# A two-layer decoder trunk with a hierarchical expert mixer: another order of TensorE and VectorE where the expert slots begin, and one hold of the weight queue less

## The chip, the cores and the metric

The kernel runs on one core of a Trainium2 chip. Its engines are TensorE (PE; its weight loads are shown as PEld), VectorE (DVE), ScalarE (ACT), GpSimd (POOL) and SyncE (SP), which here only issues DMAs. The metric is the device time of one execution in microseconds (us), lower is better.

## What is computed

The reference computes two layers for 512 prompt tokens and 64 sample tokens of width 1024. Each layer has a mixer (projection, chunk mixing, differential attention with a paged cache, output projection) and then a hierarchical mixture of experts, on which the change bears:

```python
def hier_moe(x, g2, r_g, r_e, w_gate, w_up, w_down):
    h = rmsnorm(x, g2).reshape(b * t, d)
    pg = jax.nn.softmax((h @ r_g).astype(jnp.float32), axis=-1)
    gi = jnp.argmax(pg, axis=-1)
    gw = jnp.max(pg, axis=-1)
    le = (h @ r_e).astype(jnp.float32).reshape(-1, N_GROUPS, E_PER)
    le_sel = jnp.take_along_axis(le, gi[:, None, None], axis=1)[:, 0]
    tw, ti = lax.top_k(jax.nn.softmax(le_sel, axis=-1), TOP_K)
    ...
    hg = jnp.einsum('nd,edf->nef', h, w_gate)
    hu = jnp.einsum('nd,edf->nef', h, w_up)
    a = jax.nn.silu(hg) * hu * gates.astype(h.dtype)[..., None]
    return jnp.einsum('nef,efd->nd', a, w_down).reshape(b, t, d)
```

There are 4 groups of 4 experts, a token uses 2 experts of its best group, and everything is float32.

## The kernel before

The tokens are five tiles of 128 rows, four of the prompt (0 to 3) and one of the sample group (`TP` = 4). `SEQ` is the order in which tiles leave the mixer: 0, 1, 2, 4, 3.

**Expert slots.** Experts are sorted by how many tokens chose them. Thirteen slots of 128 rows (`SLOTS`) then run one after the other; a slot holds one expert's tokens or parts of two. For a slot, GpSimd gathers the token rows from `h_rows` in HBM (`hT<-h_rows,igat`, line 648), PE turns them (`turn_in`), VectorE moves the result to SBUF (line 2119), PE multiplies with gate and up (`up`, two halves) and with down (`down`), and GpSimd scatters the result into `y_rows` (line 656). Slot n's gather is issued while slot n-3 to n-2 runs.

**The entry of the slots.** A token's place in its slot is its rank among the tokens that chose the same expert. `chosen(t)` on VectorE writes the choice `M` of a tile, and `token_ranks` on PE counts ranks by small products of `M` with a triangle and ones. Tile 3 is the last. So that slot 0 need not wait for it, its rows are gathered from the four other tiles first (`gather_first`, line 632, `ws<-h_rows,ifirst`) by an index that `places`, `early_hot(0, "first")` and `first_index` make; `first_turn` turns them, without closing the sum in PSUM, and `first_late` adds tile 3's rows by a product of `hn2` with a one-hot matrix (`oS,qk`), once the last ranks are known (VectorE lines 1984 to 1986). `hn2` is the normed tile from ScalarE (line 1457), which also stores it to `h_rows` (`h_last`). `turned(3, (0,))` and `turned(3, (1,))` on VectorE move the two halves of the turned tile 3, which PE's `logits` read.

**Fillers.** `keep_busy(n)` multiplies the identity with itself n times into a PSUM bank that nobody reads (line 731). A float32 product stands in the trace as two rows.

**Weights.** An expert's weights are three pieces of 1 MB, loaded by SyncE in the order of `LOADS` into ten buffers: six of `ring`, and the buffers `kc`, `vc`, `v` and `kva`, idle by then. SyncE's queue issues them in order; each waits (`piece_used`) until PE has freed the buffer. Besides, piece 3 (the fourth, counted from 0) waits until the first slot's rows have landed, piece 4 until tile 3's store has, and piece 5 until the second slot's rows have:

```python
                    if i == N_DENSE + 3:
                        sp.wait_ge(*hs_in[0].at("hs", "m", 0))
                    if i == N_DENSE + 4:
                        sp.wait_ge(*h_last.at("h"))
                    if i == N_DENSE + 5:
                        sp.wait_ge(*hs_in[1].at("hs", "m", 1))
```

GpSimd's `wait` is a wait and then a semaphore increment of its own, two steps of its queue.

**Entry of layer 1.** Behind the last slot PE runs `keep_busy(32, "I")` and then turns the first tile of x, when VectorE (line 2195) has added what the experts gave.

Of the kernel before, what the change touches and what calls it, by code (L numbers as in the profile page):

```python
# [23 lines left out]
NT = 5  # L24
TP = 4
# [22 lines left out]
N_DENSE = N_IN + N_OUT  # L48
# [158 lines left out]
def program(nc, totals, d):  # L207
    Count.loops, Count.every, Count.layer = [], [], 0
    with ExitStack() as ctx:  # L209
# [236 lines left out]
        @block.sync  # L446
        def _(sp):

            for c in [*read.values(), piece_used, kc_used, vc_used, x_ready, *hs_used]:
                sp.sem_inc(c.sem, c.begin)  # L450
            def x_load(t):
                n = NROW if t == TP else P
                sp.dma_start(x[0:n, t, :], d["xs"] if t == TP else d["xp"][t * P:(t + 1) * P, :]).then_inc(*x_in[t].inc(by=16))

            x_load(0)
            for l in layers():
                expert_at = {}
                for i in range(W_LAYER):

                    if l * PER_LAYER + freed_before(i) + CREDIT > 0:  # L460
                        sp.wait_ge(piece_used.sem, l * PER_LAYER + (freed_before(i) + CREDIT))
                    if i == 2 and l == 0:
                        for t in range(1, NT):
                            x_load(t)
                        sp.dma_start(c32[:, P:NC32], d["c32"][:, P:NC32]).then_inc(*c32_in.inc(by=16))
                        sp.dma_start(cat_cols[:, 0:NC16], d["c16"]).then_inc(*c16_in.inc(by=16))
                    elif i == 2:

                        Count.layer = l - 1
                        sp.wait_ge(*high_in[TP].at("high"))  # L470
                        Count.layer = l
                    if i == N_DENSE:

                        sp.wait_ge(*full["O"].at("o", TP - 1))
                        sp.wait_ge(*full[SO_AT[3]].at("so", 3))
                    if i == N_DENSE + FIRST_OTHER:

                        sp.wait_ge(*k_stored.at("k"))
                        sp.wait_ge(*v_stored.at("v"))
                    if i == N_DENSE + 3:  # L480
                        sp.wait_ge(*hs_in[0].at("hs", "m", 0))
                    if i == N_DENSE + 4:
                        sp.wait_ge(*h_last.at("h"))
                    if i == N_DENSE + 5:
                        sp.wait_ge(*hs_in[1].at("hs", "m", 1))
                    at = l * W_LAYER + i
                    if i >= N_DENSE:
                        pos, part = LOADS[i - N_DENSE]
                        if pos not in expert_at:
                            if not expert_at:  # L490
                                sp.wait_ge(*dve_s.at("order"))
                            expert_at[pos] = sp.value_load(order[0:1, pos:pos + 1], min_val=0, max_val=E - 1)
                        at = expert_at[pos] * PER_EXPERT + (l * W_LAYER + N_DENSE + part)
                    sp.dma_start(piece(i), d["w"][bass.DynSlice(at, 1), :, :].rearrange("a p n -> (a p) n")
                                 ).then_inc(*landed[SLOT[i]].inc("w", i, by=16))
                n_extra = extra_slots(sp, "sp")

                def load(key, b, number, q):
                    e = sp.value_load(flags[0:1, bass.DynSlice(number + 1, 1)] if key == "x" else flags[0:1, number + 1:number + 2], min_val=0, max_val=E - 1)
                    for j in range(PER_EXPERT):  # L500
                        i = EXTRA_AT[key] + b * PER_EXPERT + j
                        sp.wait_ge(piece_used.sem, l * PER_LAYER + q * (2 * PER_EXPERT) + (max(i - RING + 1, W_LAYER) + CREDIT))
                        sp.dma_start(piece(i),
                                     d["w"][bass.DynSlice(l * W_LAYER + e * PER_EXPERT + (N_DENSE + j), 1), :, :].rearrange("a p n -> (a p) n")
                                     ).then_inc(*landed[SLOT[i]].inc("w", i, by=16))

                extras(sp, n_extra, load, arrivals=landed)

            for t in range(NT):
                n = NROW if t == TP else P  # L510
                sp.wait_ge(x_ready.sem, L * NT + t + 1)
                sp.dma_start(d["ys"] if t == TP else d["yp"][t * P:(t + 1) * P, :], x[0:n, t, :]).then_inc(*stored.inc(by=16))
            sp.wait_ge(stored.sem, stored.now())
            sp.wait_ge(*v_stored.at("v"))
            sp.wait_ge(*va_stored.at("va"))
            sp.wait_ge(*k_stored.at("k"))
# [3 lines left out]
        def _(pool):  # L520
# [3 lines left out]
            def wait(sem, value):  # L524


                pool.wait_ge(sem, value)
                pool.sem_inc(pool_passed, 1)  # L528
# [20 lines left out]
            for l in layers():  # L549
# [76 lines left out]

                def gather_first():

                    wait(*h_stored.at("h", TP))
                    wait(*dve_s.at("first_in"))  # L630
                    wait(*pool_c.at("zero"))
                    pool.indirect_dma_start(first_rows, None, h_rows[0:TP * P, :], bass.IndirectOffsetOnAxis(ifirst[:, 0:1], 0),
                                            bounds_check=TP * P - 1, oob_is_err=False).then_inc(*hs_in[0].inc("hs", "m", 0, by=16))

# [73 lines left out]
        def _(pe):  # L708
# [17 lines left out]
            def keep_busy(n, u="J", operand=ident):  # L726

                claim(u)
                cols = operand.shape[-1]
                for _ in range(n):  # L730
                    pe.matmul(bank(u)[0:cols, 0:cols], operand, operand)
# [20 lines left out]
            pe.wait_ge(id_in.sem, 16)  # L752
            for l in layers():
                if l:
                    keep_busy(32, "I")

                def turn_input(t):
                    if l == 0:
# [282 lines left out]
                def logits(t, halves=(0, 1)):  # L1041

                    for hf in halves:
                        if hf == 0:
                            claim("O")
                        pe.wait_ge(*read[f"T{hf}"].at("x", t, hf))
                        for j in range(HALF):
                            k = hf * HALF + j
                            mm(bank("O")[:, t * NR:(t + 1) * NR], hT[:, k, t * P:(t + 1) * P], par[:, PAR["router"]][:, k * NR:(k + 1) * NR],
                               start=(k == 0), stop=(k == KD - 1), inc=full["O"].inc("logits", t) if k == KD - 1 else None)  # L1050

                def token_ranks(places):

                    claim("I")
                    for n in places:
                        pe.wait_ge(*dve_s.at("M", SEQ[min(n, NT - 1)]))
                        c = SEQ[n] if n < NT else NT
                        for m in range(min(n + 1, NT)):
                            j = SEQ[m]
                            mm(bank("I")[:, c * E:(c + 1) * E], c16[:, B_BEFORE if m == n else B_ONES], M[:, j * E:(j + 1) * E],  # L1060
                               start=(m == 0), stop=(m == min(n, NT - 1)),
                               inc=full["I"].inc("ranks", places[-1]) if (n == places[-1] and m == min(n, NT - 1)) else None)
# [17 lines left out]
                def first_turn(hf):  # L1080

                    pe.wait_ge(*hs_in[0].at("hs", "m", 0))
                    claim(f"T{hf}")
                    for j in range(HALF):
                        k = hf * HALF + j
                        mm(bank(f"T{hf}")[:, j * P:(j + 1) * P], first_rows[:, k * P:(k + 1) * P], ident, start=(j == 0), stop=False, loose=True)
# [55 lines left out]
                turn_half("x", TP - 1, 1)  # L1142
                keep_busy(2)
                logits(TP - 1, (1,))
                first_turn(0)
                first_turn(1)
                keep_busy(1)
                token_ranks(range(NT - 1, NT + 1))
                keep_busy(2)
                first_late()  # L1150

                def index_rows(g):
# [391 lines left out]
        def _(dve):  # L1544
# [44 lines left out]
            for l in layers():  # L1589
# [370 lines left out]
                add_out(0, TP - 1)  # L1960
                higher_of(TP)
                lower_of(TP)
                turned(TP - 1, (0,))
                dve.wait_ge(*full["I"].at("ranks", NT - 2))
                places((slice(0, (TP - 1) * E), slice(TP * E, NT * E)), NT - 2)
                places_ahead(slice(0, NT))
                def early_hot(m, label=None):
                    hot(m, slice(0, TP - 1))
                    hot(m, slice(TP, NT), label)

                early_hot(0, "first")
                dve.wait_ge(*full["I"].at("first"))
                vec.tensor_reduce(work[:, 0:1], bank("I")[:, 0:3], AX.X, ALU.add).then_inc(*read["I"].inc("first"))
                dve.wait_ge(*read["I"].at("first"))
# [358 lines left out]
```

## Time and profile before

| | |
|---|---|
| median of 3 runs | 966.42 us (963.98, 966.42, 966.60) |
| the profiled execution | 966.18 us |
| its span, first to last instruction | 964.5 us |
| PE busy | 925.6 us, 96% |
| VectorE, ScalarE, GpSimd busy | 396.7, 245.9, 189.2 us |
| mean granted clock of TensorE in the span | 0.983 |

The profile is one execution. Busy time says how much of the span an engine worked, not what the end waits for. The granted clock is a share of 2.4 GHz; 0.5 is 1.2 GHz. In the timeline, a row of PE begins at its first product and lasts to the modelled end of its last one.

### The profile page before, as it was taken

Reading aid. Unit: us, or ns where it says so; the run is one execution under the profiler, and the core shown is the slowest. Engines: PE = TensorE matmul, PEld = TensorE weight load, DVE = VectorE, ACT = ScalarE, POOL = GpSimd, SP = SyncE. Lnnn points to the kernel's source line nnn. Section 1 sums busy time; section 2 is a strip of 40 time slices with the busy share of each in tenths; the row PEclk is TensorE's granted clock in tenths of the full one; section 3 lists DMA queues with packets and bytes.
Section 4 is the critical chain, followed back from the end, with each engine's and each line's share of the span. In section 5 each row is a group of like instructions: output and inputs, shape, how many; then the busy total and the mean of one; then the engine's idle time right before and its main releaser. Section 6 shows DMA issues by size and latency. Waiting matters only on the chain. (4 is left out here: it accounts for less than half of the span.)

```text
span 964.5 us, 13915 instructions
## 1 busy us (share of the span) xinstructions
PE 925.6 (96%) x5114; PEld 448.0 (46%) x5114; DVE 396.7 (41%) x1007; ACT 245.9 (25%) x493; POOL 189.2 (20%) x263
## 2 busy tenths in 40 slices
PE   9999999999998999999899999999999989999991
PEld 5444445556446443334554344455564454343330
DVE  2403225666456562111333122456673754611123
ACT  3111346642011021111131123766321011111110
POOL 2333201331100211111134032023230011111100
PEclk9999999999998999999999999999999989999996
DMA  9716004351017899998662050134210359999976
GB/s 345 279 43 272 1 1 137 88 176 45 22 61 261 308 415 399 398 411 349 252 250 69 36 237 1 59 108 159 75 45 22 135 214 392 412 388 406 422 271 231
DMA packets 39197, 197.51 MB, mean 205 GB/s; under 512 B 7096, under 2 KB 7224, under 8 KB 23248
## 3 DMA queue, kind: packets, MB, share of 16 engines
q1 hardware_dynamic: 19456, 136.03, 35.3%
q0 software_dynamic: 15312, 45.72, 13.8%
q10 hardware_dynamic: 4352, 14.76, 4.2%
q8 instruction: 45, 0.74, 0.3%
q14 instruction: 32, 0.26, 0.1%
HBM read 176.20 MB, written 28.84 MB: 213 GB/s over the span
## 5 line engine op out<-in xcount | busy, mean ns | idle before, releaser
L715 PE MATMUL ps<-ring,hT 128*128 128x512 f32 (+3 forms) x1312 | 398.3, 585 | 0.9 <-ACT ring L1406 0.6
L715 PEld LDWEIGHTS ps<-ring,hT 128*128 128x128 f32 (+2 forms) x1312 | 151.0, 153 | 197.9 <-issue 194.2
L715 PE MATMUL ps<-ring,cat 128*128 128x512 f32 (+2 forms) x560 | 181.8, 597 | 0.0
L715 PEld LDWEIGHTS ps<-ring,cat 128*128 128x128 f32 (+2 forms) x560 | 65.7, 157 | 81.0 <-issue 79.3
L2119 DVE TENSOR_TENSOR hT<-ps,par 128x512 f32<-128x512 f32 x52 | 33.7, 686 | 151.0 <-PE ps L713 148.1
L656 POOL DMA_INDIRECT y_rows<-hn,isca x26 | 26.3, 1011 | 230.0 <-ACT hn L1484 225.5
L535 POOL TENSOR_TENSOR st<-st,half 128x1 f32<-128x1 f32 (+3 forms) x60 | 63.6, 1061 | 11.0 <-POOL st L533 10.8
L533 POOL TENSOR_SCALAR st<-st 128x1 f32<-128x1 f32 (+3 forms) x60 | 14.8, 247 | 228.1 <-DVE st L1594 82.0
L1594 DVE TENSOR_REDUCE st<-sqj 128x8 f32<-128x512 f32 x20 | 13.5, 682 | 111.5 <-ACT sqj L1318 111.4
L715 PE MATMUL ps<-hT,ring 128*128 128x512 f32 x128 | 57.1, 599 | 0.7 <-DVE tmp L1651 0.7
L1484 ACT COPY hn<-ps 128x1024 f32<-128x1024 f32 x24 | 24.3, 1012 | 96.3 <-PE ps L715 91.1
L715 PE MATMUL ps<-kva,hT 128*32 128x512 f32 (+1 forms) x128 | 43.7, 596 | 0.0
L541 POOL DMA_DIRECT2D kc<-in_ck x32 | 24.6, 768 | 96.2 <-PE ps L715 71.7
L1390 ACT ACTIVATE ring<-ps,st 128x128 f32<-128x128 f32 (+3 forms) x64 | 33.2, 524 | 27.8 <-DVE st L1718 27.7
L1318 ACT ACTIVATE sqj<-ps,st 128x512 f32<-128x512 f32 (+1 forms) x20 | 13.7, 686 | 96.2 <-PE ps L715 89.6
L715 PEld LDWEIGHTS ps<-hT,ring 128*128 128x128 f32 x128 | 23.7, 190 | 29.9 <-issue 28.4
L648 POOL DMA_INDIRECT hT<-h_rows,igat x24 | 25.4, 1058 | 58.3 <-DVE isca L2017 52.8
L1467 ACT ACTIVATE cat<-ps 128x256 f32<-128x256 f32 x26 | 10.0, 383 | 102.1 <-PE ps L715 102.1
L541 POOL DMA_DIRECT2D vc<-in_cv x32 | 17.6, 550 | 87.8 <-PE ps L715 71.9
L1573 DVE TENSOR_TENSOR hT<-ps,g_sb 128x512 f32<-128x512 f32 x20 | 13.0, 687 | 48.4 <-PE ps L713 48.2
L715 PE MATMUL ps<-v,hT 128*32 128x512 f32 (+2 forms) x96 | 29.1, 595 | 0.4 <-SPq L167 0.4
L715 PE MATMUL ps<-kc,cat 128*32 128x512 f32 (+1 forms) x128 | 29.4, 596 | 0.0
(278 smaller groups left out, 1134.2 us busy)
## 6 DMA issues: line engine op xcount, KB each, us to landing
ring<-in_w SPq DMA_DIRECT2D x84, 1024.0 KB, 10.4
kc<-in_w SPq DMA_DIRECT2D x10, 1024.0 KB
vc<-in_w SPq DMA_DIRECT2D x10, 1024.0 KB
v<-in_w SPq DMA_DIRECT2D x10, 1024.0 KB
kva<-in_w SPq DMA_DIRECT2D x10, 1024.0 KB
kc<-in_ck POOLq DMA_DIRECT2D x32, 256.0 KB, 3.7
vc<-in_cv POOLq DMA_DIRECT2D x32, 256.0 KB, 3.3
h_rows<-qk ACTq DMA_DIRECT2D x10, 512.0 KB, 2.6
```

What stands on the lines that cost most here:

```text
L533: nc.gpsimd.tensor_scalar(stat["ms"][at, 0:n], src, 1.0 / size, EPS, ALU.mult, ALU.add).then_inc(*pool_c.inc())
L535: nc.gpsimd.tensor_tensor(dst, stat["ms"][at, 0:n], half[at, 0:n], ALU.pow).then_inc(*pool_c.inc(*label))
L541: pool.dma_start(buffer(b % 2, g), view(d[table][bass.DynSlice(l * NPOOL + page, 1)])).then_inc(*arrived[b % 2].inc("kv", b, by=16))
L648: pool.indirect_dma_start(hs[:, b, :], None, h_rows, bass.IndirectOffsetOnAxis(index, 0), bounds_check=TOK - 1, oob_is_err=False).then_inc ...
L656: pool.indirect_dma_start(rows, bass.IndirectOffsetOnAxis(index, 0), y_sb[:, b, :], None, bounds_check=rows.shape[0] - 1, oob_is_err=False ...
L715: ins = pe.matmul(out, lhsT, rhs, start=start, stop=stop, skip_group_check=loose)
L1318: nc.scalar.activation(sqj[at, t % 2, :], bank(u)[at, :], ACT.Square, scale=stat["rs"][at, t:t + 1]).then_inc(*act_s.inc("sq", name, t))
L1390: ins = nc.scalar.activation(e_sb[:, n % 2, m, 0:(i + 1) * P], bank(f"S{n % 2}", m)[:, 0:(i + 1) * P], ACT.Exp, bias=stat["nb"][:, c:c + 1 ...
L1484: nc.scalar.copy(y_sb[:, b, :], ps[:, 6:8, :].rearrange("p a n -> p (a n)")).then_inc(*read["O"].inc("down", *key))
L1573: vec.tensor_tensor(hT[:, hf * HALF:(hf + 1) * HALF, t * P:(t + 1) * P], bank(f"T{hf}").rearrange("p (j t) -> p j t", j=HALF), g, ALU.mult ...
L1594: vec.tensor_reduce(stat["ssk"][:, 8 * t:8 * t + 8], groups(sqj[:, t % 2, :], 8, DK), AX.X, ALU.add).then_inc(*dve_s.inc("ss" + name, t))
L2119: vec.tensor_tensor(hsT[:, b, hf * HALF:(hf + 1) * HALF, :], bank(f"T{hf}").rearrange("p (j t) -> p j t", j=HALF), g, ALU.mult).then_inc(* ...
```

## The change

Five edits, in both layers (the number of fillers at a layer's beginning in layer 1 alone):

- SyncE no longer waits for the second slot's rows ahead of piece 5.
- In `gather_first`, GpSimd's wait for the cleared target comes first, not last.
- 39 fillers for 32 at the beginning of layer 1.
- PE at the entry of the slots: five fillers, the last ranks and one filler now stand ahead of `first_turn`; behind it stood one filler, the ranks and two fillers.
- VectorE: `turned(3, (0,))` behind `early_hot(0, "first")` and no longer ahead of `places`.

```diff
@@ -481,8 +481,6 @@
                     if i == N_DENSE + 4:
                         sp.wait_ge(*h_last.at("h"))
-                    if i == N_DENSE + 5:
-                        sp.wait_ge(*hs_in[1].at("hs", "m", 1))
                     at = l * W_LAYER + i
@@ -626,9 +624,9 @@
                 def gather_first():
 
+                    wait(*pool_c.at("zero"))
                     wait(*h_stored.at("h", TP))
                     wait(*dve_s.at("first_in"))
-                    wait(*pool_c.at("zero"))
@@ -752,7 +750,7 @@
                 if l:
-                    keep_busy(32, "I")
+                    keep_busy(39, "I")
@@ -1142,11 +1140,11 @@
                 logits(TP - 1, (1,))
+                keep_busy(5)
+                token_ranks(range(NT - 1, NT + 1))
+                keep_busy(1)
                 first_turn(0)
                 first_turn(1)
-                keep_busy(1)
-                token_ranks(range(NT - 1, NT + 1))
-                keep_busy(2)
                 first_late()
@@ -1960,7 +1958,6 @@
                 lower_of(TP)
-                turned(TP - 1, (0,))
                 dve.wait_ge(*full["I"].at("ranks", NT - 2))
@@ -1969,6 +1966,7 @@
                 early_hot(0, "first")
+                turned(TP - 1, (0,))
                 dve.wait_ge(*full["I"].at("first"))
```

The changed program's line numbers are 2 lower from SyncE's part on.

TensorE at the entry of the slots, before. `par,hT` are the logits, `c,ws` is `first_turn`, `M,c` are the ranks, `oS,qk` is `first_late`, line 731 is a filler:

```order
L715 MATMUL ps<-par,hT 128x20 [waits read_T1]
L715 MATMUL ps<-par,hT 128x20 x3
L715 MATMUL ps<-c,ws 128x128 [waits read_T0,hs_in0]
L715 MATMUL ps<-c,ws 128x128 x3
L715 MATMUL ps<-c,ws 128x128 [waits read_T1,hs_in0]
L715 MATMUL ps<-c,ws 128x128 x3
L731 MATMUL ps<-c 128x128 [waits read_J]
L715 MATMUL ps<-M,c 128x16 [waits dve_s,read_I]
L715 MATMUL ps<-M,c 128x16 x4
L715 MATMUL ps<-M,c 128x16 [waits dve_s]
L715 MATMUL ps<-M,c 128x16 x4
L731 MATMUL ps<-c 128x128 [waits read_J]
```

and in the changed kernel:

```order
L713 MATMUL ps<-par,hT 128x20 x3
L729 MATMUL ps<-c 128x128 [waits read_J]
L729 MATMUL ps<-c 128x128 x4
L713 MATMUL ps<-M,c 128x16 [waits dve_s,read_I]
L713 MATMUL ps<-M,c 128x16 x4
L713 MATMUL ps<-M,c 128x16 [waits dve_s]
L713 MATMUL ps<-M,c 128x16 x4
L729 MATMUL ps<-c 128x128 [waits read_J]
L713 MATMUL ps<-c,ws 128x128 [waits read_T0,hs_in0]
L713 MATMUL ps<-c,ws 128x128 x3
L713 MATMUL ps<-c,ws 128x128 [waits read_T1,hs_in0]
L713 MATMUL ps<-c,ws 128x128 x3
```

The ranks moved from behind the wait for the gather (`hs_in0`) to ahead of it, with six fillers about them, and `first_late` now follows `first_turn` directly.

SyncE's queue at the fourth to sixth piece, before:

```order
L494 ISA [waits hs_in0,piece_used]
L494 DMA v<-in_w 128x2048
L494 ISA [waits h_last,piece_used]
L494 DMA ring<-in_w 128x2048
L492 TENSOR_LOAD order [waits hs_in1,piece_used]
L492 ISA x2
L494 ISA
L494 DMA kva<-in_w 128x2048
```

and in the changed kernel:

```order
L492 ISA [waits hs_in0,piece_used]
L492 DMA v<-in_w 128x2048
L492 ISA [waits h_last,piece_used]
L492 DMA ring<-in_w 128x2048
L490 TENSOR_LOAD order [waits piece_used]
L490 ISA x2
L492 ISA
L492 DMA kva<-in_w 128x2048
```

The wait for the second slot's rows (`hs_in1`) is gone ahead of the `kva` piece, and with it from all that stands behind it in this queue.

## Rows read from the trace of the kernel before

**Rows 1.** The page: busy us (share of the span) and instructions of each engine.

```profile
PE 925.6 (96%) x5114; PEld 448.0 (46%) x5114; DVE 396.7 (41%) x1007; ACT 245.9 (25%) x493; POOL 189.2 (20%) x263
```

**Rows 2.** Waits of PE, then of SyncE: us in total, times, longest.

```profile
PE ps L715 <- DMA ws<-h_rows,ifirst: 5.3, 2, 3.1
PE ps L713 <- DVE x L2195: 2.0, 1, 2.0
...
SPq L494 <- PE ps L715: 452.2, 34, 68.3
```

**Rows 3.** Stretches: length, busy us of PE, PEld, DVE, ACT, POOL; PEclk, DMA, GB/s.

```profile
304.00:309.50 5.50, 5.50 (x33) 5.33 (x34) 0.95 (x8) 0.76 (x1) 0.00 (x0) 0.50 1.02 357
480.20:483.60 3.40, 3.40 (x9) 1.89 (x8) 2.88 (x5) 1.21 (x3) 1.50 (x2) 0.51 1.04 319
```

**Rows 4.** Timeline, layer 0's entry: start, us, engine, line, what [idle before].

```profile
299.65 1.17 POOL L632 DMA_INDIRECT ws<-h_rows,ifirst  x1 [14.48 <-issue]
...
303.27 0.17 DVE L1864 SCALAR_TENSOR_TENSOR M<-st 128x16 bf16<-128x16 f32 x1
...
304.00 3.78 PE L715 MATMUL ps<-c,ws 128*128 128x128 f32 x16 [2.23 <-DMA ws<-h_rows,ifirst]
...
311.48 1.95 PE L715 MATMUL ps<-kc,hT 128*128 128x512 f32 x4
```

**Rows 5.** Timeline, layer 1's entry of the slots, PE.

```profile
779.14 3.78 PE L715 MATMUL ps<-c,ws 128*128 128x128 f32 x16 [3.08 <-DMA ws<-h_rows,ifirst]
...
784.47 2.05 PE L715 MATMUL ps<-oS,qk 128*128 128x128 f32 x16
```

**Rows 6.** Timeline, layer 0, ahead of the first gather.

```profile
294.20 0.40 PE L715 MATMUL ps<-M,c 128*128 128x16 bf16 x10
...
295.08 0.28 DVE L1902 SCALAR_TENSOR_TENSOR o_sb<-ps,M 128x48 f32<-128x48 f32 x2
...
298.25 0.16 DVE L1973 TENSOR_REDUCE o_sb<-ps 128x1 f32<-128x3 f32 x1 [0.51 <-PE ps L715]
```

**Rows 7.** Timeline: gathers of slots 1 and 3, slot 1's turn, the sixth piece.

```profile
314.91 1.09 POOL L648 DMA_INDIRECT hT<-h_rows,igat  x1 [13.00 <-DVE isca L2017]
...
319.44 1.09 PE L713 MATMUL ps<-c,hT 128*128 128x128 f32 x8 [0.23 <-DMA hT<-h_rows,igat]
...
320.21 0.34 SPq L494 DMA_DIRECT2D kva<-in_w  x1
...
330.63 0.99 POOL L648 DMA_INDIRECT hT<-h_rows,igat  x1 [12.29 <-DVE isca L2017]
...
789.95 1.10 POOL L648 DMA_INDIRECT hT<-h_rows,igat  x1 [13.75 <-DVE isca L2017]
...
794.14 1.09 PE L713 MATMUL ps<-c,hT 128*128 128x128 f32 x8
```

**Rows 8.** The stretch 311 to 315, with the columns of rows 3.

```profile
311.00:315.00 4.00, 3.99 (x18) 1.84 (x16) 3.65 (x17) 0.00 (x0) 0.09 (x1) 1.00 0.05 20
```

**Rows 9.** DMA queues, 330:334: packets, MB, share of 16 engines; no q0 row.

```profile
q1 hardware_dynamic: 228, 1.70, 101.0%
```

**Rows 10.** The same, 334:338, then 338:340; q1 SyncE's weights, q0 GpSimd's gathers, scatters.

```profile
q0 software_dynamic: 131, 0.29, 18.3%
...
q0 software_dynamic: 13, 0.02, 2.7%
```

**Rows 11.** All 26 scatters of line 656.

```profile
DMA to landing us min/median/max: 3.2/8.7/11.2
```

**Rows 12.** Timeline, PE at the beginning of layer 1, then of layer 0.

```profile
470.34 7.38 PE L731 MATMUL ps<-c 128*128 128x128 f32 x64 [1.38 <-ACT hn L1482]
479.76 1.78 PE L713 MATMUL ps<-c,x 128*128 128x128 f32 x8 [2.03 <-DVE x L2195]
481.33 6.53 PE L715 MATMUL ps<-ring,hT 128*128 128x512 f32 x12
...
8.17 5.39 PE L715 MATMUL ps<-ring,hT 128*128 128x512 f32 x12
```

## The prediction

> **What bounds the kernel now.** I read the engines' busy shares first: PE is busy 925.6 us, 96% of the span [rows 1], so time can only come out of its 39 us of idling (half of them behind the last product) or out of stretches in which its clock is at the lower level. Next the list of what PE waited for [rows 2]: the dearest wait is for the gather of the first slot's rows (`ws<-h_rows,ifirst`), 5.3 us in two waits, one at each layer's entry of the slots; then 2.0 us at the entry of layer 1 (`DVE x L2195`). No weight piece is in that list, and SyncE in turn waits 452 us for PE to free buffers [rows 2], so weights follow PE and are not the bound. The wait for the second slot's rows costs 0.2 us in layer 0 and nothing in layer 1 [rows 7]. Last the granted clock by stretches [rows 3]: behind a wait of 2.2 and one of 2.0 us [rows 4, 12] it is at 0.50 and 0.51, that is 1.2 of 2.4 GHz, for 5.5 and 3.4 us of work, and the entry of layer 1's slots shows the same 3.78 us for its first turn as layer 0's [rows 4, 5]. All edits touch these three places.
>
> **Part 1, PE at the entry of the slots.** In layer 0 PE idles 2.23 us from 301.77, turns the first rows from 304.00 when their gather has landed, and only then counts ranks; the late correction (`oS,qk`) follows, and slot 0's products start at 311.48 [rows 4]. In layer 1 the turn starts at 779.14 after 3.08 us of idling, the correction takes 784.47 to 786.52 and slot 0 follows [rows 5]. The change puts work into the wait. Five fillers are ten of the rows of which 64 took 7.38 us [rows 12]: 1.15 us, so PE idles from 302.9 instead of 301.8. M of the last tile is written at 303.27 + 0.17 = 303.44 [rows 4], the ranks then take 0.40 as at full clock at 294.20 [rows 6], and one filler 0.2 to 0.3: PE is through at about 304.15, when the rows have landed (304.0). The turn of the first rows is 16 products like the correction's 16, which take 2.05 us once the clock is back [rows 5]; now it takes 3.78 [rows 4]. The correction follows with no work between, since DVE's three short steps between the ranks and it now run beside the turn. So 304.15 + 2.05 + 2.05 = 308.25 for 311.48: **3.2 us earlier**. Layer 1: the turn at 779.1, slot 0 at 783.2 for 786.52: **3.3 us**. This rests on the clock staying up: the longest idle falls from 2.2 and 3.1 us to pieces of about 0.6. If it does fall, half of the next 3 us or so of work is lost, 1.5 us.
>
> **Part 2, DVE and GpSimd ahead of the first gather.** `turned` of tile 3's half (0.69 us) leaves its place between the ranks' arrival and `places`. PE ends those ranks at 294.60, `places` starts at 295.08 [rows 6], so DVE's chain gains 0.37. But DVE then idles 0.51 us for PE's index products, until 298.25 [rows 6], and these stand in PE's queue behind output rows which the change doesn't touch. The 0.69 us fits into 0.37 + 0.51. Worth 0 to 0.1 us. On GpSimd the `zero` wait has long been met; moved to the front it takes a wait and an increment, two of the queue's steps, out of the 1.24 us between DVE's last reduction (298.25 + 0.16) and the gather at 299.65 [rows 4, 6], about 0.1 by estimate. The gather lands up to 0.2 earlier; since PE's fillers and ranks last until 304.15 in layer 0, I count 0 there and nothing in layer 1 (bound: 0 to -0.2 each). DVE's half is turned by about 298.1, when PE's logits ask for it; what it is late adds at most 0.1.
>
> **Part 3, the hold given up.** Now SyncE issues pieces 4 and 5 once the first rows (304.0) and tile 3's store have landed, and then stands until the second slot's rows are there; the sixth (`kva`) goes at 320.21 [rows 7]. The stretch 311 to 315 therefore has a DMA share of 0.05 [rows 8], and the gather of slot 1 (issued 314.91, PE released 319.44, 4.5 us; in layer 1 789.95, and PE finds it there at 794.14, 4.2 or less [rows 7]) meets an empty set of DMA engines. Without the hold, pieces 6 to 10 (their buffers held the cache or w_out, whose last products are over by 299) go out by about 310. Seven pieces of 1.05 MB from 306 on at 1.70 MB in 4 us [rows 9] take 17 us, to 323. Slot 1's gather, issued 3.2 us earlier at 311.7, has about 5 of these 7.3 MB still queued beside it.
>
> The row nearest to that is slot 3's gather, the only one issued alone (no scatter ahead of it) while SyncE has several pieces queued: issued at 330.63 [rows 7], not one byte moved on GpSimd's queue q0 until 334 [rows 9], then it had 18.3% of the engines' time in 334 to 338 and 2.7% in 338 to 340 [rows 10]. It was done between 338 and 340, 8 to 9 us after its issue, and it moved 0.31 MB, where slot 1's full 128 rows of 4 KB are 0.52. The scatters, most of them beside weights, have a median of 8.7 us [rows 11]. The other end is the 4.5 us of today. I take 9.0 us, since the case is slot 3's. Then slot 1's rows land at 320.7, where PE turned them at 319.44: **+1.3 us**, the 3.2 us of part 1 and 1.3 more gone. PE reaches that wait 3.2 us earlier, at about 316.0, and idles 4.7 us. Layer 1: issue at 786.65, landed 795.65 for 794.14: **+1.5 us**. An idle of 4.7 us is longer than those of 2.2 and 2.0 us behind which the clock is down [rows 3, 4, 12], so it falls here. The price by rows: in the entry of layer 1 twelve rows of products take 6.53 us, where at the start of the kernel, at full clock, they take 5.39 [rows 12], 1.1 us more; in the slots' entry 5.5 us at 0.50 [rows 3] cost 2.7. I take **1.7 us in each layer**. The lead in weights buys nothing, as none is waited for.
>
> The Trainium skill (DMA: Bandwidth & Descriptors, section Queues, rings and completion order) says that each DMA engine goes round the queues it has work for, packet by packet. By that alone the gather would have a good share from its first packet; slot 3's rows differ, with nothing for over 3 us and then a fifth. The rival "equal turn" below takes the rule at its word.
>
> **Part 4, 39 fillers for 32 at the entry of layer 1.** 64 rows take 7.38 us from 470.34; 78 take 8.99, to 479.33, and the first half of x is ready at 479.76 [rows 12]. The idle shrinks from 2.0 to 0.4 us and the stretch at 0.51 [rows 3] goes: the 1.1 us of the twelve rows and about 0.2 in the turn ahead of them, **-1.3 us**. Ends: 0 (the clock falls anyway) and -1.7 (half of 3.4 us). Too many fillers would cost what they overrun; there are 0.4 us left.
>
> **The sum**, against the profiled execution's own 966.18 us (span 964.5, 1.7 around it; the median of the runs shown is 966.42): -1.3 + (1.3 + 1.7) + (1.5 + 1.7) = +4.9, so **971.1 us**. Its own range, with 8.0 to 9.7 us for the gather and 1.1 to 2.7 for the clock: 967.9 to 974.5.
>
> **Rivals.** (a) *Equal turn*: the gather beside the weights is hardly slower, 5.2 us. Then 311.7 + 5.2 = 316.9 for 319.44, 791.85 for 794.14, PE's wait is 1 us, the clock stays: -2.5 - 2.3 - 1.3 = -6.1, 960.1. For it: the first gather was issued at 299.65 beside the tail of three pieces and landed in 4.35 us [rows 4]. Against: that tail was nearly over, and slot 3. (b) *Half way*: 7.0 us. -0.7 - 0.5 with the clock lost over a 2.8 us wait, +1.3 twice, -1.3: 966.4, no change. (c) *The clock falls in the new entry too*, in the 0.6 us idles before and behind the ranks, above all in layer 1, where PE idles once more until the rows land at 779.1: 1.5 us on top of the forecast, and slot 1's gather is issued later by as much, 972.6 to 974.1. (d) *The change doesn't do what it says*: pieces 6 to 10 are held by something else, the gather stays alone at 4.5 us and PE's 0.2 us wait stays: -3.2 - 3.3 - 1.3 = 958.4. The decisive point between faster and slower is the gather's time: every us above 4.5 costs one in each layer, from about 2 us of idling the clock comes on top, and at 7 us nothing is left.
>
> **How the numbers follow.** Forecast 0.55, (c) 0.08, (b) 0.13, (a) 0.18, (d) 0.06. The range leaves out most of (d), the lower part of (a) and the upper edge of (c), under 0.2: 959.8 to 974.5. A measurement of this kernel tells about 0.3% (2.9 us) from no change: slower above 969.3, faster below 963.5. Of the forecast's 0.55 some 0.07 lie between 967.9 and 969.3. Slower: 0.48 + 0.08 = 0.56; same: 0.07 + 0.12 = 0.19; faster: 0.18 + 0.06 + 0.01 = 0.25.
>
> **What would show it.** Part 1: no clock of 0.5 between the logits and slot 0, the correction directly behind the turn of the first rows, slot 0's first product at 308.3 and 783.2. Part 2: the first gather's wait gone from PE's list or below 0.5 us. Part 3: `kva` issued near 307; a new wait of PE for `hT<-h_rows,igat` of 4 to 5 us in each layer with a clock of 0.5 behind it. If that wait is under 1.5 us, (a) or (d) holds and the forecast is wrong in sign. Part 4: clock 1.00 from 480 on.

## The result and the profile after

The changed kernel takes 974.07 us (970.98 to 975.74, four runs) beside 965.85 us (963.98 to 966.6, four runs) for the kernel before: the ratio is 1.0084, with a 95% interval from 1.006 to 1.0109. It is slower by 8.2 us, where 4.9 were forecast; the 974.07 lie inside the range, near its upper end. The profiled execution took 975.74 us (span 974.0), 9.6 more than the profiled one of before, 966.18.

The waits of PE in the kernel after (us in total, times, longest):

```profile
PE ps L711 <- DMA hT<-h_rows,igat: 9.9, 2, 5.0
...
PE ps L713 <- SPq L167: 1.4, 1, 1.4
...
PE ps L713 <- DVE M L1862: 1.3, 2, 0.6
```

The 5.3 us for `ws<-h_rows,ifirst` and the 2.0 us for `x` [rows 2] are gone from the list. 9.9 us for the second slot's rows have come instead, in two waits, one in each layer. The timeline of layer 0 in the kernel after (start, us, engine, line, what):

```profile
298.39 0.16 DVE L1971 TENSOR_REDUCE o_sb<-ps 128x1 f32<-128x3 f32 x1 [0.27 <-PE ps L713]
...
299.68 1.17 POOL L630 DMA_INDIRECT ws<-h_rows,ifirst  x1 [14.38 <-DVE ifirst L1973]
...
303.73 0.41 PE L713 MATMUL ps<-M,c 128*128 128x16 bf16 x10 [0.63 <-DVE M L1862]
...
304.56 3.26 PE L713 MATMUL ps<-c,ws 128*128 128x128 f32 x16
...
307.45 0.34 SPq L492 DMA_DIRECT2D kva<-in_w  x1
307.66 1.95 PE L713 MATMUL ps<-oS,qk 128*128 128x128 f32 x16
307.98 2.96 SPq L492 DMA_DIRECT2D ring<-in_w  x4
...
309.62 1.95 PE L713 MATMUL ps<-kc,hT 128*128 128x512 f32 x4
...
313.05 1.09 POOL L646 DMA_INDIRECT hT<-h_rows,igat  x1 [11.00 <-DVE isca L2015]
```

And PE alone from there, with the same columns; the last row is slot 2's turn:

```profile
322.30 1.97 PE L711 MATMUL ps<-c,hT 128*128 128x128 f32 x8 [4.95 <-DMA hT<-h_rows,igat]
324.32 5.39 PE L713 MATMUL ps<-vc,hT 128*128 128x512 f32 x8
...
334.19 0.98 PE L711 MATMUL ps<-c,hT 128*128 128x128 f32 x7
```

`kva` goes at 307.45 for 320.21 [rows 7], four more pieces right behind it. The correction stands directly behind the first rows' turn, with no ranks between. Slot 0 starts at 309.62 for 311.48 [rows 4], but slot 1's turn only at 322.30 for 319.44 [rows 7]. Layer 1, PE in the kernel after:

```profile
782.40 3.28 PE L713 MATMUL ps<-c,ws 128*128 128x128 f32 x16
785.51 1.95 PE L713 MATMUL ps<-oS,qk 128*128 128x128 f32 x16
787.47 1.95 PE L713 MATMUL ps<-kc,hT 128*128 128x512 f32 x4
...
800.11 1.97 PE L711 MATMUL ps<-c,hT 128*128 128x128 f32 x8 [4.91 <-DMA hT<-h_rows,igat]
...
812.03 0.66 PE L711 MATMUL ps<-c,hT 128*128 128x128 f32 x4
```

The same wait, 4.91 us. Next the stretches around the turns (the columns of rows 3: length, busy us of PE, PEld, DVE, ACT, POOL; PEclk, DMA share, GB/s):

```profile
303.90:307.30 3.40, 3.40 (x25) 3.40 (x22) 1.14 (x9) 1.00 (x1) 0.00 (x0) 0.50 1.00 325
...
321.00:327.80 6.80, 5.45 (x12) 3.08 (x13) 4.08 (x12) 0.00 (x0) 0.00 (x0) 0.50 1.04 426
480.00:487.00 7.00, 6.73 (x51) 5.68 (x51) 3.08 (x5) 1.36 (x3) 0.78 (x2) 1.00 0.86 299
781.80:785.20 3.40, 3.40 (x23) 3.40 (x20) 1.08 (x9) 0.94 (x1) 0.00 (x0) 0.50 0.99 320
798.80:805.60 6.80, 5.45 (x12) 3.08 (x13) 4.08 (x12) 0.00 (x0) 0.00 (x0) 0.50 1.03 424
```

TensorE's clock is at 1.2 GHz (0.50) not only behind the gather's wait but also at the new entry of each layer's slots, during the first rows' turn; at the beginning of layer 1 (480 to 487) it stays at 2.4 GHz. The DMA queues in the kernel after, first in the four us behind the gather's issue, then from 318 to 322 (packets, MB, share of 16 engines):

```profile
q1 hardware_dynamic: 240, 1.70, 101.4%
```

```profile
q1 hardware_dynamic: 162, 1.18, 70.5%
q0 software_dynamic: 158, 0.53, 33.0%
```

For four us not a packet of the gather; then 158 packets of GpSimd's queue beside 162 of the weights', but only 0.53 MB beside 1.18. The last of the 158 are of slot 2's gather, which GpSimd issues 2.0 us behind slot 1's in both kernels (at 315.04 here, at 316.90 before).

Where the time went, profile against profile. In the kernel before, slot 2's turn stands at 329.16 and 803.86, layer 1's first gather is issued at 773.92 (after: 777.50), and slot 11's second half waits 0.40 us for a piece of weights, where it waits 1.44 in the kernel after.

| Stretch (us before to us after) | measured | forecast |
|---|---|---|
| layer 0, first gather's issue to slot 0 (11.83 to 9.94) | -1.9 | -3.2 |
| slot 0 to slot 1's turn (7.96 to 12.68) | +4.7 | +4.5 |
| slot 1's turn to slot 2's (9.72 to 11.89) | +2.2 | +1.7 |
| beginning of layer 1 | -1.4 | -1.3 |
| layer 1, first gather's issue to slot 0 (12.60 to 9.97) | -2.6 | -3.3 |
| slot 0 to slot 1's turn (7.62 to 12.64) | +5.0 | +4.8 |
| slot 1's turn to slot 2's (9.72 to 11.92) | +2.2 | +1.7 |
| slot 11, wait for weights | +1.0 | 0 |
| sum (the spans differ by 9.5) | +9.2 | +4.9 |

### The profile page after: what moved, and what is told of

It reads as the page before. It is cut to its first block and busy times, and to the rows that moved or that the text cites. A ratio compares the mean times of both kernels' runs of the same rounds, so it can differ in the third digit from the quotient of the medians.

```text
span 974.0 us, 13965 instructions
## 1 busy us (share of the span) xinstructions
PE 931.2 (96%) x5140; PEld 451.8 (46%) x5140; DVE 397.0 (41%) x1007; ACT 246.3 (25%) x493; POOL 190.3 (20%) x263
## 5 line engine op out<-in xcount | busy, mean ns | idle before, releaser
L711 PE MATMUL ps<-c,hT 128*128 128x128 f32 x192 | 27.7, 290 | 9.9 <-DMA hT<-h_rows,igat 9.9
L711 PEld LDWEIGHTS ps<-c,hT 128*128 128x128 f32 x192 | 22.3, 148 | 22.1 <-issue 12.1
L1469 ACT COPY cat<-ps 128x256 f32<-128x256 f32 x26 | 9.7, 373 | 90.6 <-PE ps L711 87.8
```

The costliest lines, as they stand in the source:

```text
L711: ins = pe.transpose(out, lhsT, rhs)
```

## The experiments

Two theories stand against each other. *The gather* (G in the expectations): beside the weights that the hold kept back, slot 1's gather takes 9 us for 4.5, PE waits for it, and the clock falls behind that wait. *The rest* (R): the new order itself is what costs, and the hold is neutral. The kernel before ran again beside the first four experiments (median 965.05, 13 runs) and beside the second four (964.91, 32 runs); ratios are against it. Beside these medians the changed kernel's 974.07 us are 9.0 and 9.2 more.

**1. The changed kernel with the hold back.**

```
                     if i == N_DENSE + 4:
                         sp.wait_ge(*h_last.at("h"))
+                    if i == N_DENSE + 5:
+                        sp.wait_ge(*hs_in[1].at("hs", "m", 1))
```

> The changed kernel with SyncE's hold of the sixth piece put back, all else as changed. Theory G (the gather of slot 1 beside queued weights is what costs): that gather takes 4.5 us again, PE waits at most 0.5 us for it, no clock of 0.5 behind it; the rest of the change keeps what it gained in the profile (slot 0 earlier by 2.0 us in layer 0 and 2.7 in layer 1, layer 1's entry 1.4): about 960 us. Theory R (the new order costs by itself and the hold is neutral): 973 to 975 us.

Measured 958.72 us, ratio 0.9929 [0.9912, 0.9945]. Slot 1's gather and turn in this kernel's timeline of layer 0, the one issued at 313.62, the other through with its wait at 318.17:

```profile
313.62 1.09 POOL L648 DMA_INDIRECT hT<-h_rows,igat  x1 [11.78 <-DVE isca L2017]
...
318.17 1.09 PE L713 MATMUL ps<-c,hT 128*128 128x128 f32 x8 [0.25 <-DMA hT<-h_rows,igat]
```

4.5 us and a wait of 0.25. One wait of SyncE is the whole difference between 974.07 and 958.72: the gather is the cause of the loss, and what else the change does gains 0.7%. This kernel beats both.

**2. The kernel before without the hold**, the mirror of it.

```
-                    if i == N_DENSE + 5:
-                        sp.wait_ge(*hs_in[1].at("hs", "m", 1))
```

> The kernel before without the hold, nothing else. G: slot 1's gather takes 9.2 us for 4.5, PE waits about 5 us in each layer, and the clock behind it costs 2.2 us as in the changed kernel: 2 x 6.9 = 14, about 980 us. Somewhat less, 976, if the wait falls together with less weight traffic left, since PE comes 2 to 3 us later here. R: 966 us as before.

Measured 977.22 us, ratio 1.0132 [1.0114, 1.015]. In its list of waits the old and the new one stand side by side:

```profile
PE ps L711 <- DMA hT<-h_rows,igat: 9.3, 2, 5.1
PE ps L713 <- DMA ws<-h_rows,ifirst: 5.3, 2, 2.9
```

Given up alone, the hold costs 12 us, at the place that the theory says and inside the 976 to 980 expected. In the changed kernel it costs 15.3 (974.07 - 958.72); no run says where the 3 us between them come from.

**3. 39 fillers alone**, in the kernel before.

```
-                    keep_busy(32, "I")
+                    keep_busy(39, "I")
```

> The kernel before with 39 fillers for 32 at the beginning of layer 1. Both theories: the stretch at clock 0.5 from 480.2 is gone, -1.3 us, 964.6 us. If the executions differ in where the clock's fall lies, down to 0.

Measured 965.17 us, ratio 1.0004 [0.9993, 1.0016]: nothing, which is the lower end of what was expected, and the 1.3 us are not there. Its profile shows what was wanted, the second row being twelve rows of products at full clock:

```profile
479.54 1.26 PE L713 MATMUL ps<-c,x 128*128 128x128 f32 x8
480.98 5.39 PE L715 MATMUL ps<-ring,hT 128*128 128x512 f32 x12 [0.17 <-issue]
```

But so does the profile of experiment 4, which has 32 fillers:

```profile
475.94 1.32 PE L713 MATMUL ps<-c,x 128*128 128x128 f32 x8 [1.13 <-DVE x L2195]
477.43 5.39 PE L715 MATMUL ps<-ring,hT 128*128 128x512 f32 x12 [0.17 <-issue]
```

Of the four kernels profiled with 32 fillers (before, experiments 2, 4 and 5) only the one before fell to 1.2 GHz there. PE's wait for x ahead of it was also the longest in that profile, 2.03 us beside 1.69, 1.13 and 1.02, so x itself comes at different times. The 6.53 us [rows 12] are one execution's, not the kernel's, and by these profiles the edit took away what mostly was not there.

**4. PE's new order alone**, in the kernel before.

```
+                keep_busy(5)
+                token_ranks(range(NT - 1, NT + 1))
+                keep_busy(1)
                 first_turn(0)
                 first_turn(1)
-                keep_busy(1)
-                token_ranks(range(NT - 1, NT + 1))
-                keep_busy(2)
                 first_late()
```

> The kernel before with PE's new order at the entry of the slots alone, hold kept. G: slot 0 starts 2.0 and 2.7 us earlier as in the changed kernel's profile, nothing is given back: 961.3 us; with the clock at full all through the entry 3.2 and 3.3, 959.4. R: slower than before, 970 or more.

Measured 959.2 us, ratio 0.9943 [0.9926, 0.996]. PE in layer 0 of it:

```profile
304.32 2.02 PE L715 MATMUL ps<-c,ws 128*128 128x128 f32 x16
306.18 1.95 PE L715 MATMUL ps<-oS,qk 128*128 128x128 f32 x16
308.13 1.96 PE L715 MATMUL ps<-kc,hT 128*128 128x512 f32 x4
```

Slot 0 at 308.13, where the prediction's part 1 has 308.25 with the clock up. Nearly the whole gain of experiment 1 comes from this reordering.

**5. DVE's and GpSimd's edits alone**, in the kernel before.

```
+                    wait(*pool_c.at("zero"))
                     wait(*h_stored.at("h", TP))
                     wait(*dve_s.at("first_in"))
-                    wait(*pool_c.at("zero"))
...
-                turned(TP - 1, (0,))
...
                 early_hot(0, "first")
+                turned(TP - 1, (0,))
```

> The kernel before with VectorE's move of the half tile and GpSimd's order of waits alone. Both theories: 0 to -0.4 us in all, that is no change that can be measured; in the trace the first gather is issued 0.1 to 0.2 us earlier against DVE's row ahead of it.

Measured 964.73 us over 12 runs, ratio 0.9987 [0.9973, 1.0]: 0 to 0.3%, not to be told from none. In its profile the first gather is issued 1.14 us behind VectorE's last reduction ahead of it, for 1.24 before: the 0.1 us that was expected in the trace.

**6. The hold two pieces later**, in the changed kernel: how much the weights ahead of the gather count.

```
+                    if i == N_DENSE + 7:
+                        sp.wait_ge(*hs_in[1].at("hs", "m", 1))
```

> The changed kernel with the hold put back two pieces later: pieces 6 and 7 go out, 8 and on wait for slot 1's rows. G: between the ends. The queued weights are through about 3 us behind the gather's issue, it takes 6 to 7 us for 9.2, PE waits about 2 us: 964 to 967 us. R: 974.

Measured 967.38 us, ratio 1.0021 [1.0002, 1.0039]: half way between 958.72 and 974.07, 0.4 above the range expected. Its ten runs spread from 964.16 to 970.10, and the profiled one took 966.38. The gather and the turn in its timeline of layer 0:

```profile
311.71 1.09 POOL L648 DMA_INDIRECT hT<-h_rows,igat  x1 [9.42 <-DVE isca L2017]
...
318.88 1.57 PEld L713 LDWEIGHTS ps<-c,hT 128*128 128x128 f32 x8 [2.95 <-DMA hT<-h_rows,igat]
```

7.2 us, and a wait of 2.9; in layer 1 the wait is 1.2. Its DMA queues, from 312 to 316 and from 317 to 319:

```profile
q1 hardware_dynamic: 226, 1.66, 99.8%
q0 software_dynamic: 3, 0.01, 0.7%
```

```profile
q0 software_dynamic: 216, 0.74, 90.9%
q1 hardware_dynamic: 18, 0.05, 6.1%
```

The first four us are nearly the same as without any hold: 3 packets of the gather move. Then the weights run out, and GpSimd's queue has the engines to itself at 0.37 MB/us. So two things lengthen the gather, a late start while weights flow and a small share afterwards; the hold two pieces later spares it only the second. In the changed kernel they weigh the same. Its gather has its first packets 4.0 us behind its issue and is through 5.3 us later, where in the kernel before, on idle DMA engines, the first packets come at 1.6 us and the gather is through 2.9 us later: 2.4 us more for each. Why the start is late no run shows.

**7. Experiment 1 with eight fillers for five** ahead of the ranks.

```
-                keep_busy(5)
+                keep_busy(8)
```

> e1 with 8 fillers for 5 ahead of the ranks, so that PE has no idle of 0.6 us before them. If those idles make the clock fall in the new entry (3.3 us for the first turn for 2.05), it stays up here, 1.2 us less in each layer than e1: 2 us under e1. If the clock falls for another reason, as e1.

Measured 960.24 us, ratio 0.9945 [0.9926, 0.9963], where 2 us under experiment 1 were expected; they did not come. More fillers buy nothing that can be measured, though its one profile shows the full clock from the start to the tail.

**8. Twenty fillers in front of slot 1's turn**, in the changed kernel, so that PE works while it waits for the gather; the gather itself stays slow.

```
                     if n in INDEX_AT:
                         index_rows(INDEX_AT[n])
+                    if n == 0:
+                        keep_busy(20)
```

> The changed kernel with 20 fillers (4.6 us) on PE just ahead of the turn of slot 1's rows, in the time in which it waits for them. They can't make the gather faster; they keep PE's clock up. If the clock behind the wait costs 2.2 us in each layer, 4.4 us less than the changed kernel, 969.7; if the clock is no price, 974, and 975 if the fillers overrun the wait.

Measured 970.02 us, ratio 1.005 [1.0035, 1.0066], where 969.7 was expected. PE in its layer 0:

```profile
317.22 4.71 PE L729 MATMUL ps<-c 128*128 128x128 f32 x40
322.99 1.09 PE L711 MATMUL ps<-c,hT 128*128 128x128 f32 x8 [1.06 <-DMA hT<-h_rows,igat]
```

The turn takes 1.09 us for 1.97, 0.7 later than in the changed kernel, since the gather landed later. So of the 15.3 us between the changed kernel and experiment 1 three to four are the clock behind the wait (974.07 - 970.02, or 3.3 by the two ratios) and the other 11 remain with the gather slow and that clock up. The two profiles place them: from slot 0 to slot 1's turn this kernel takes 13.37 and 12.14 us, experiment 1 7.98 and 7.69, together 9.8 us more, of the 10.5 by which the two profiled executions differ. The 1.5 us left over of the medians may be the clock at the entry, which differs from execution to execution; no run takes them apart.

## Why the prediction was right in its direction and short in its size

**What bounds.** Right. PE's share is 96% in both kernels, and the terms of the table above are idling or slow clock of PE.

**Part 1, the entry.** The order of events and the times with the clock up were right: experiment 4 has slot 0 within 0.1 us of the forecast. The step that failed is "This rests on the clock staying up: the longest idle falls from 2.2 and 3.1 us to pieces of about 0.6". In the profiled execution it fell in both layers, the first turn took 3.26 us for the 2.05 of the sum, and the gain was 1.9 and 2.6 for 3.2 and 3.3. That is rival (c), to which I gave 0.08, and the measured 974.07 us lie at the upper end of its 972.6 to 974.1. All ten profiles together show how it stands: with the old order (before, experiments 2, 3 and 5) all eight entries of the slots have a stretch at 1.2 GHz; with the new one (after, experiments 1, 4, 6, 7 and 8) five of twelve have. The 0.63 us wait for `M` does not explain all five: in layer 0 of experiment 1 the clock is down from 301.2, while PE still works on the logits, ahead of the five fillers and of that wait (length, busy us and clock as in rows 3):

```profile
301.20:308.00 6.80, 6.80 (x42) 6.74 (x42) 2.89 (x18) 2.43 (x2) 0.57 (x1) 0.50 0.79 265
```

In these profiles the reordering makes the fall rarer and does not end it, so neither "it stays" nor "it falls" is the right term for a median, but a part of the 1.5 us per layer.

**Part 2.** Right within what can be told: 0 to 0.3% in experiment 5, and the first gather is issued at 299.68 for 299.65 [rows 4]. The 0.1 us of GpSimd's order is there: from VectorE's reduction (298.39 + 0.16) to the gather 1.13 us for 1.24. VectorE's move gains nothing, as reckoned: its idle falls from 0.51 to 0.27 us, and the reduction still comes 4.06 us behind the start of the ranks ahead of it (4.05 before).

**Part 3, the hold.** Right, and the heart of the matter. Slot 1's gather is issued at 313.05, PE is released at 322.30: 9.2 us for the 9.0 taken from slot 3's rows [rows 9, 10]. (Done between 338 and 340 and issued at 330.63, slot 3's gather took 7.4 to 9.4 us; the "8 to 9" of the prediction is narrower than its rows.) PE idles 4.95 and 4.91 us for the forecast 4.7. That the gather is issued 1.3 us later than forecast comes from part 1's clock, not from here. Two pieces were mis-sized or left out. The clock behind the wait was taken at 1.7 us in each layer and measured 2.17 (11.89 - 9.72) and 2.2: the stretch at 0.50 is 6.8 us long, of which PE works 5.45. Half of that, 2.7 us, is what work at half the clock adds; the kernel before has an idle of 0.47 us between the turn and the products of gate and up, which the slower turn fills, and 2.2 are left. The weights' wait of 1.44 us at slot 11 of layer 1 was not foreseen; but experiment 4, which keeps the hold, has 1.39 us there, experiment 1 has 0.92 and experiment 2, without the hold, none that is listed. So giving up the hold is not what makes it, and where it comes from was not settled. "The lead in weights buys nothing" stands.

**Equal turn, rival (a).** Wrong by its time, and yet half right as a mechanism. Once the gather's packets come, there is one for each of the weights', 158 to 162 (in layer 1, from 795.5 to 799.5, 160 to 168). The Trainium skill (DMA: Bandwidth & Descriptors, section Queues, rings and completion order) has each DMA engine change queues at packets, and by these counts the trace agrees. The rival's price was wrong for two reasons that the rows show. A packet of the gather is on average 0.53 MB / 158 = 3.4 KB and one of the weights 1.18 / 162 = 7.3 KB, so an equal turn is a third of the bytes. And for the first four us the gather has no turn at all. Part of that is there without weights too: in the kernel before, with the engines idle, the gather issued at 314.91 moves nothing for 1.6 us, 0.06 MB by 317 and 0.42 MB in the next two us (the DMA queues of before from 315 to 317, then from 317 to 319; same columns):

```profile
q0 software_dynamic: 14, 0.06, 22.2%
...
q0 software_dynamic: 130, 0.42, 59.4%
```

**Part 4, the fillers.** The size in the two profiles was right (-1.4 for -1.3), its meaning wrong. The step that failed is "The idle shrinks from 2.0 to 0.4 us and the stretch at 0.51 goes": it was there in one execution only, and experiment 3 finds nothing. I had read the state of the clock in one profile as the kernel's own. Taken at 0 the forecast would have been +6.2 us, nearer to the 8.2 measured.

**The sum.** Against the profile of before it is +9.6 for +4.9: 1.3 and 0.7 at the entries, 0.2 and 0.2 at the two waits, 0.5 and 0.5 behind them, 1.0 at slot 11, less 0.1 at the beginning of layer 1, and 0.4 in the rest. The gains were cut by the clock and the losses came as reckoned, with the clock's price added.

## What to carry to other kernels

A hold that leaves the DMA engines empty for some us can be what keeps a small, urgent gather short: before giving it up, look for a gather of the same kernel that already runs beside queued weights and take its time, not that of the one under the hold. When an idle stretch is what the clock falls behind, count a fall as something that happens in part of the executions, and ask of a profile of one execution, before pricing a stretch at 1.2 GHz, whether other stretches of the same kind have it too. Changes that come together should be taken apart: here the reordering of PE was worth 0.6 to 0.7%, hidden under one dropped wait that cost 1.6%.

## What the runs showed of the hardware that I had not expected

- A gather that GpSimd issued while SyncE's pieces were flowing moved next to nothing for about four us, whether five of the pieces that the hold kept back were queued or two (240 packets of weights and none of it in the changed kernel, 226 and 3 in experiment 6). On idle engines it is 1.6 us.
- Behind that, its share was one packet for one, 158 to 162, which is 33% of the engines' time.
- PE fell to 1.2 GHz in one execution and not in another with the same work and the same idles. The entry's turn took 3.26 us in the kernel after, 2.02 in experiment 4, both behind an idle of 0.63 us for `M`.
- Idles of 4.2 to 5.1 us had a stretch of 6.8 us at 1.2 GHz behind them all four times (both layers of the changed kernel and of experiment 2); filled with work, as in experiment 8, there was none. The 2.9 us of experiment 6 had such a stretch too (318.4 to 325), the 1.2 us in its layer 1 none.
